# First FFN, second token group: the input product in seven block products instead of eight

**Trace summary.** How to read it: one execution, slowest core, us unless ns; L and a number is a source line. 1 busy time by engine, 2 the same in 40 slices (tenths; PEclk the granted TensorE clock), 3 DMA queues, 4 the chain that set the end, 5 groups by cost and what they waited for, 6 DMA issues and landing times.

```text
span 1541.7 us, 25178 instructions; the slowest of 8 cores (1522.0 to 1541.7 us)
## 1 busy us (share of the span) xinstructions
PE 1452.6 (94%) x9341; PEld 863.5 (56%) x9410; DVE 846.9 (55%) x1223; ACT 558.3 (36%) x875; POOL 133.1 (9%) x246
## 2 busy tenths in 40 slices
PE   2999999999999999999999899999899999899995
PEld 1666666544444567756654464444788765344454
DVE  0243324564113466762376487248788536799456
ACT  1221112253111365562126466112555311555334
POOL 2001111001011000000000001000000011001000
PEclk9999999999999999999999999999999999999998
DMA  9999999779669787669575965738365597466822
GB/s 203 164 166 188 202 179 197 129 120 217 97 96 173 119 227 180 161 137 155 108 170 110 256 183 126 162 65 177 58 136 107 130 184 134 72 125 127 186 68 97
DMA packets 94904, 227.08 MB, mean 147 GB/s; under 512 B 10768, under 2 KB 36112, under 8 KB 94608
## 3 DMA queue, kind: packets, MB, share of 16 engines
q0 software_dynamic: 37072, 126.93, 51.5%
q1 hardware_dynamic: 57136, 96.40, 20.3%
q10 hardware_dynamic: 576, 2.14, 0.4%
HBM read 299.64 MB, written 40.11 MB: 220 GB/s over the span
## 4 chain that ended last, share of the span: by engine, by line
PE 79%; DMA 8%; DVE 5%; issue 4%; ACT 3%; SPq 1%; POOL 0%; DVEq 0%; ACTq 0%; POOLq 0%
PE ps L391 55%; PE ps L488 16%; PE ps L737 4%; DMA VS<-R 3%; PE ps L616 3%; DMA ring<-w_ada 2%; DMA XS<-w_ada 1%; DVE VB L1122 1%; DVE VB L1125 1%; DVE R L1122 1%; PE ps L409 1%; DVE hB L1122 1%; DMA XS<-tp_dr 1%; ACT scr L804 1%; ACT L804 1%
## 5 line engine op out<-in xcount | busy, mean ns | idle before, releaser
L391 PE MATMUL ps<-R,ring 128*128 128x348 bf16 (+1 forms) x2229 | 382.5, 331 | 9.1 <-DMA ring<-ffn_w_in 5.4
L391 PEld LDWEIGHTS ps<-R,ring 128*128 128x128 bf16 x2240 | 218.4, 98 | 167.3 <-issue 9.6
L391 PE MATMUL ps<-hB,ring 128*128 128x512 bf16 x1311 | 295.8, 383 | 11.7 <-ACT scr L804 5.8
L391 PE MATMUL ps<-hA,ring 128*128 128x348 bf16 x1824 | 277.6, 311 | 6.2 <-ACT scr L804 3.5
L804 ACT ACTIVATE scr<-ps 128x1024 f32<-128x1024 f32 (+3 forms) x174 | 141.6, 814 | 378.6 <-PE ps L391 335.8
L391 PEld LDWEIGHTS ps<-hA,ring 128*128 128x128 bf16 x1824 | 176.0, 97 | 101.3 <-issue 7.9
L391 PEld LDWEIGHTS ps<-hB,ring 128*128 128x128 bf16 x1344 | 131.8, 99 | 170.2 <-issue 18.3
L1122 DVE TENSOR_TENSOR R<-ps,scr 128x1024 bf16<-128x1024 f32 (+2 forms) x64 | 69.5, 1096 | 196.8 <-PE ps L391 159.1
L804 ACT ACTIVATE scr<-VB 128x1044 f32<-128x1044 f32 (+3 forms) x56 | 51.5, 919 | 304.7 <-DVE VB L1125 115.5
L1125 DVE SCALAR_TENSOR_TENSOR VB<-ps,modT,XS 128x1044 f32<-128x1044 f32 (+4 forms) x48 | 44.6, 931 | 87.8 <-PE ps L391 59.8
L1728 POOL DMA_DIRECT2D ring<-ffn_w_in x88 | 47.0, 538 | 464.6 <-PE ps L391 241.0
(11 more groups left out here) (221 smaller groups left out, 1662.2 us busy)
## 6 DMA issues: line engine op xcount, KB each, us to landing
ring<-ffn_w_in POOLq DMA_DIRECT2D x88, 512.0 KB, 8.2
ring<-w_in POOLq DMA_DIRECT2D x40, 512.0 KB, 9.5
ring<-ffn_w_out POOLq DMA_DIRECT2D x48, 352.0 KB, 9.4
XS<-tp_dr SPq DMA_DIRECT2D x48, 288.0 KB, 4.6
ring<-w_ada POOLq DMA_DIRECT2D x18, 512.0 KB, 11.6
tp_dr<-VS SPq DMA_DIRECT2D x32, 288.0 KB, 10.3
XS<-x_b SPq DMA_DIRECT2D x16, 512.0 KB, 11.0
VS<-R SPq DMA_DIRECT2D x128, 64.0 KB, 6.8
```

The lines of the kernel that those rows point to most:

```text
L391: ins = e.matmul(o, lt, rt[:, c0:c0 + n], start=(k == 0), stop=(k == nk - 1))
```

**Old kernel.**

| what | value |
|---|---|
| median of the runs | 1540.47 us (1539.85 to 1673.58) |
| profiled execution, its own time | 1543.25 us |
| its span on the slowest core (core 2) | 1541.7 us |
| spans of the eight cores | 1522.0 to 1541.7 us |
| TensorE busy | 1452.6 us (94%) |
| VectorE busy | 846.9 us (55%) |
| ScalarE busy | 558.3 us (36%) |
| chain of waits | TensorE 79%, DMA 8%, VectorE 5% |

**Reference program.**

```python
def swiglu(h, w_in, w_out):
    gt, up = jnp.split(h @ w_in, 2, axis=-1)          # (T, 1024) @ (1024, 2 * 2816)
    return (jax.nn.silu(gt) * up) @ w_out

# decoder_layer
h = x * (1 + sc1) + sh1
x = layer_norm(DN_ALPHA * x + FFN_RES * gt1 * swiglu(h, ffn1_w_in, ffn1_w_out), ln1_g, ln1_b)
h = x * (1 + sc2) + sh2
m, new_conv, new_pool = hybrid_mixer(h, conv_prev, pool_prev, ...)
x = layer_norm(DN_ALPHA * x + gt2 * m, ln2_g, ln2_b)
h = x * (1 + sc3) + sh3
x = layer_norm(DN_ALPHA * x + FFN_RES * gt3 * swiglu(h, ffn2_w_in, ffn2_w_out), ln3_g, ln3_b)
```

**Modification.** f1b goes through the seven-product routine that f2a and f2b use, with its token sums in the buffer XS, its weight sums in VS and one token sum in place in `hB`. As these buffers are taken during f1b, other work moves: the convolution state is loaded into `hB` and summed during f1a; the pooling state is loaded and summed during o1a, where f1b's token sums and first weight sums are formed too; the load of the pooling weights, the first fold load and the first three residual feeds come after f1b's last product; the folds start two output blocks later and go two or three to a block.

```diff
-            def __init__(self, g, hh, tbuf, other, xb, yb, cb):
+            def __init__(self, g, hh, tbufs, other, xb, yb, cb):
...
+        thirds = lambda base: [base[:, i * 2088:(i + 1) * 2088] for i in range(3)]
+        Q1 = Quad(GB, h_t["b"], [xs_bf[:, 4176:6224], xs_bf[:, 0:2048], xs_bf[:, 2048:4096]], h_t["a"], ([0], [1]), [2], [3])
...
-            return u < 2 or u % 2 == 0 or st == "f2b" and u == FC - 1
+            return u < 2 or u % 2 == 0 or st != "f2a" and u == FC - 1
+
+        FOLDS = [(), (), (0, 1), (2, 3), (4, 5, 6), (7, 8, 9), (10, 11, 12), (13, 14, 15)]
...
 # TensorE
-            ffn_in(GB, "f1b", "0b", hook_f1b)
+            winograd(GB, Q1, "f1b", "0b", lambda u: bg.step(1) if paced("f1b", u) else None)
             bg.drain()
             def hook_o1b(oc):
-                if oc:
-                    fold_step(2 * oc)
-                    fold_step(2 * oc + 1)
...
+                for n in FOLDS[oc]:
+                    fold_step(n)
...
 # ScalarE
             def h0b(c):
+                V.wait_ge(e, ("scs", KC - 1))
...
-            ffn_in(GB, "f1b", [(V, ("sum", "1a"))], lambda j: bg.step(1))
+            winograd(Q1, "f1b", "1a", lambda u: bg.step(1) if paced("f1b", u) else None)
...
 # VectorE, f1a
+                if j >= 15:
+                    sample_conv_state(j - 15)
+                if j == FC - 1:
+                    sample_conv_state(KC - 1)
...
 # VectorE, o1a
+                if oc == 4:
+                    A.wait_ge(e, ("h", "0b", 3))
+                    token_sum(Q1, "f1b", 1)
+                if oc in (4, 5):
+                    for c in range(4 * oc - 16, 4 * oc - 12):
+                        sample_pool_state(c)
+                if oc == 6:
+                    A.wait_ge(e, ("h", "0b", 7))
+                    for i in (2, 3, 4):
+                        token_sum(Q1, "f1b", i)
+                    weight_sum("f1b", 0, 3, 2, 1, 4)
...
-            ffn_in(GB, "f1b", hook_f1b)
+            for c in range(KC):
+                V.wait_ge(e, ("sps", c))
+            winograd(GB, Q1, "f1b", lambda u: bg.step(1) if paced("f1b", u) else None)
             bg.drain()
             for oc in range(KC):
+                if oc == 2:
+                    fold_scale()
...
 # GpSimd queue
             def load_fold(half):
-                for i in range(8):
-                    V.wait_ge(e, ("poolw", i))
                 if half:
-                    for c in range(KC):
-                        V.wait_ge(e, ("sps", c))
+                    for i in range(8):
+                        V.wait_ge(e, ("poolw", i))
+                else:
+                    P.wait_ge(e, ("p", "f1b", FC - 1, 3))
...
+            def hook_o1b(oc):
+                if oc in (3, 4):
+                    load_fold(oc - 3)
...
 # SyncE queue
             for gi in range(NG):
+                if gi == 8:
+                    e.dma_start(out=sx480, in_=sconvT.rearrange("c p n -> p c n")).then_inc(*DM("sx480").mark(0, step=16))
...
-            e.dma_start(out=sx_buf(480), in_=sconvT.rearrange("c p n -> p c n")).then_inc(*DM("sx480").mark(0, step=16))
+                if c == 1:
+                    for gi in range(NG - 7, NG):
+                        DM("tw%d" % (gi % 7)).wait_ge(e, gi)
+                    e.dma_start(out=sx240, in_=spoolT.rearrange("c p n -> p c n")).then_inc(*DM("sx240").mark(0, step=16))
...
             bg.drain()
+            P.wait_ge(e, ("p", "f1b", FC - 1, 3))
             for c in range(3):
-                if c == 0:
-                    for k in range(KC):
-                        A.wait_ge(e, ("h", "0b", k))
+                if c == 1:
                     e.dma_start(out=VS[:, FO:FO + SLOT].bitcast(F32), in_=pool_w[:, :]).then_inc(*DM("s_pw").mark(0, step=16))
                 feed("o1b", x_d["b"], None, GB.W, c)
```

More of the change, by code:

```diff
@@ L200, in wsums @@
                      2: kn(VS[:, 6264:7288], 256), 3: kn(VS[:, 7288:8312], 256)}]
-        wsum = {"f2a": wsums(VS), "f2b": wsums(xs_bf)}
+        wsum = {"f1b": wsums(VS), "f2a": wsums(VS), "f2b": wsums(xs_bf)}
         snap = {"s16": [scr[0][:, 0:522], scr[0][:, 522:1044]], "s167": [scr[1][:, 0:522], scr[1][:, 522:1044]],
@@ L219, in __init__ @@
                 self.b21, self.b22 = hh[:, 4:8, 0:H], hh[:, 4:8, H:W]
-                self.t1, self.t2, self.t4 = [kn(tbuf[:, i * 2088:i * 2088 + 4 * H], H) for i in range(3)]
+                self.t1, self.t2, self.t4 = [kn(a[:, 0:4 * H], H) for a in tbufs]
                 self.t3 = self.b12
@@ L231, in split @@
                 return a.rearrange("p (t n) -> p t n", n=self.w)
-        QA = Quad(GA, h_t["a"], xs_bf, h_t["b"], ([0, 1], [2, 3]), [6, 7], [4, 5])
-        QB = Quad(GB, h_t["b"], VS, h_t["a"], ([0], [1]), [2], [3])
+        thirds = lambda base: [base[:, i * 2088:(i + 1) * 2088] for i in range(3)]
+        Q1 = Quad(GB, h_t["b"], [xs_bf[:, 4176:6224], xs_bf[:, 0:2048], xs_bf[:, 2048:4096]], h_t["a"], ([0], [1]), [2], [3])
+        QA = Quad(GA, h_t["a"], thirds(xs_bf), h_t["b"], ([0, 1], [2, 3]), [6, 7], [4, 5])
+        QB = Quad(GB, h_t["b"], thirds(VS), h_t["a"], ([0], [1]), [2], [3])
         def wblock(v):
@@ L287, in fold_src @@
         def fold_src(half):
-            o = 0 if half else FO
+            o = FO if half else 0
             return VS[:, o:o + SLOT]
@@ L292, in fold_dst @@
             return mean_sb[:, 0:1024].bitcast(BF16)[:, (n % 4) * 512:(n % 4) * 512 + 512]
-        def sx_buf(n):
-            return VS[:, 0:2 * KC * n].bitcast(F32).rearrange("p (c n) -> p c n", n=n)
+        sx480 = h_t["b"][:, :, :].rearrange("p c n -> p (c n)")[:, 0:2 * KC * 480].bitcast(F32).rearrange("p (c n) -> p c n", n=480)
+        sx240 = VS[:, 0:2 * KC * 240].bitcast(F32).rearrange("p (c n) -> p c n", n=240)
         ADA_AT = {("ma", "b", 2): 11, ("ma", "b", 4): 12, ("ma", "b", 6): 13, ("ma", "a", 0): 14, ("ma", "a", 2): 15,
@@ L576, in h_ready, with ffn_out @@
                     V.wait_ge(e, ("hpad", ln))
-            def ffn_out(g, st, fin, hook, mid=None):
+            def ffn_out(g, st, fin, hook):
                 for oc in range(KC):
@@ L587, in ffn_out @@
                             V.wait_ge(e, ("hid", fin, k))
-                        if mid is not None and k == FC // 2:
-                            mid(oc)
                         ins = mmk(bank(oc % 2, g), v[:, k, :], hid(g, k), k, FC)
@@ L762, in tensor_program @@
             bg.add(ln_stats(GA, "1a", GA.tiles))
-            def hook_f1b(j):
-                bg.step(1)
-            ffn_in(GB, "f1b", "0b", hook_f1b)
+            winograd(GB, Q1, "f1b", "0b", lambda u: bg.step(1) if paced("f1b", u) else None)
             bg.drain()
             def hook_o1b(oc):
-                if oc:
-                    fold_step(2 * oc)
-                    fold_step(2 * oc + 1)
[L775 to L780, removed]
+                for n in FOLDS[oc]:
+                    fold_step(n)
+            ffn_out(GB, "o1b", "f1b", hook_o1b)
             bg.add(ln_stats(GB, "1b", GB.tiles))
@@ L1062, in scalar_program @@
             for oc in range(KC):
-                if oc == 1:
-                    fold_step(0)
-                    fold_step(1)
                 square(GB, "o1b", oc)
-                if oc:
-                    fold_step(2 * oc)
-                    fold_step(2 * oc + 1)
+                for n in FOLDS[oc]:
+                    fold_step(n)
             bg.add(ln(GB, "1b", "ln1_b", 3, GB.tiles, [(DM("s_wo%d" % n), 12 + n) for n in range(4)] + [(V, ("lnv", "1a", 7))]))
@@ L1357, in sample_conv_state @@
             def sample_conv_state(c):
-                a3 = sx_buf(480)[:, c, :].rearrange("p (s k) -> p s k", k=30)
+                a3 = sx480[:, c, :].rearrange("p (s k) -> p s k", k=30)
                 DM("s_k").wait_ge(e, 2)
@@ L1368, in sample_pool_state @@
                 w = POOL_W[c // 2]
-                a3 = sx_buf(240)[:, c, :].rearrange("p (s k) -> p s k", k=15)[:, :, 16 - w:15]
+                a3 = sx240[:, c, :].rearrange("p (s k) -> p s k", k=15)[:, :, 16 - w:15]
                 DM("sx240").wait_ge(e, 0)
@@ L1634, in vector_program @@
                     ada(9 + oc // 2)
-            bg.add(ln(GA, "1a", "ln1_g", 3, GA.tiles, "o1a"))
[L1637 to L1644, removed]
+                if oc == 4:
[9 more added lines that the diff above has]
+                    weight_sum("f1b", 0, 3, 2, 1, 4)
+            bg.add(ln(GA, "1a", "ln1_g", 3, GA.tiles, "o1a"))
             P.wait_ge(e, ("o", "o1a", 7))
-            ffn_in(GB, "f1b", hook_f1b)
+            for c in range(KC):
+                V.wait_ge(e, ("sps", c))
+            winograd(GB, Q1, "f1b", lambda u: bg.step(1) if paced("f1b", u) else None)
             bg.drain()
             for oc in range(KC):
+                if oc == 2:
+                    fold_scale()
                 DM("xi%d" % (oc % 3)).wait_ge(e, ("o1b", oc))
@@ L1821, in gpsimd_program @@
             ffn_out(0, "o1a", lambda oc: load_ada(9 + oc // 2) if oc in (1, 3) else None)
```

(28 more changed lines are left out.)

**Predicted.** TensorE was taken to bound the kernel where the change acts: 1540.5 - 11.4 (seven products) + 1.5 (sums) + 1.5 (pooling products) + 1 (DMA) = about 1533 us, range 1526 to 1543 us.

**After the run.** New time over old: 1.0080, so slower.

The changed kernel takes 1552.15 us (median) where the kernel before took 1540.16 in the same comparison: ratio 1.0080, 95% interval 1.0057 to 1.0102. It is slower by some 12 us, where 7 us less were forecast; the range of 1526 to 1543 us doesn't hold it. Some runs of most kernels fell into a slower state, 5 to 16% longer; the medians given count them, the ratios and the differences between kernels do not.

A forecast was written before the change was run, and what follows sets the result against it.

The forecast's parts named there:

- TensorE bounds the stage, and the second FFN's stage of seven products tells the gain (11.35 us): First FFN's input product, second group: 154.84 us would become the 143.49 us of the second FFN's same group, gaining 11.35 us.
- Seven microseconds of sums on VectorE hold up the last residual by 1 to 2 us: Output product before the changed stage: four weight and three token sums between its last two residuals, costing 1 to 2 us.
- Three pooling products instead of two cost 1 to 2 us once, behind the last block: Behind the last output block: three pooling products instead of two would add a further 1 to 2 us.
- The moved state load costs nothing by itself, and 1 us is allowed for DMA: State loads and sums go where VectorE has room, at no cost; 1 us for fuller DMA queues, TensorE's weights being fetched ahead.
- The strongest way to a slower kernel: VectorE waits for the state in the first stage and the output stage starves, about 10 us each: some 1550 us.

**Why the prediction was wrong.**

The main cause of the measured outcome: two pieces of work that the change moved put 21 us of waiting and lowered clock on TensorE's path (9.4 us ahead of the changed stage, 11.5 us behind it), and the changed product gave 7.2 us. With both losses removed and the seven products kept, the kernel took 1529.62 us, 8.6 us less than before; with both kept and the eight products put back, 1561.53.

*TensorE bounds the stage, and the second FFN's stage of seven products tells the gain (11.35 us).* The first half holds: TensorE had hardly a gap in the stage before the change, and after it 5.9 us of waits in the start-up, much as its model, the second FFN's stage, had (6.4). The gain was mis-sized: it measured 7.2 us (154.84 to 147.65). The two stages do not have the same layer norm in the background, as was assumed: the model carries the last layer norm of the kernel, the first FFN's stage one that also writes the modulated input of the mixer, one more ScalarE pass of 1.24 us per channel block. Behind the start-up (counted up to a wait of 2.69 us for ScalarE that both stages have) the changed stage took 117.96 us and its model 115.21 us in the same execution, with ScalarE busy 69.4 and 60.4 us. After, by stretch (us, PE, PEld, DVE, ACT, POOL, PEclk, DMA share, GB/s), and ScalarE's additional pass in the first of the two:

```profile
322.04:440.00 117.96, 116.89 (x520) 47.55 (x521) 101.86 (x158) 69.41 (x110) 10.05 (x19) 1.00 0.58 109
1336.76:1451.97 115.21, 114.95 (x521) 48.41 (x521) 99.42 (x141) 60.39 (x102) 9.67 (x17) 1.00 0.64 126
```

```profile
L797 ACT ACTIVATE hA<-VB,modT 128x1024 bf16<-128x1024 f32 x8 | 9.9, 1240 | 0.7
```

That this pass makes the 2.8 us is argued from the trace and was not tried alone. Another 0.9 us is a longer start-up, 29.7 us against 28.8, and 0.5 us is the model itself, which took 144.04 us in this execution and 143.49 in the one the forecast used. On three of the eight cores the stage was 1.2 to 1.6 us longer still: on these the granted clock was 0.83 to 0.84 from 320 to 330 us, right behind the wait of 2.69 us, and on the other five 1.00.

*Seven microseconds of sums on VectorE hold up the last residual by 1 to 2 us.* This was of the right size: the sums end at 293.5 us, 1.1 us behind the stage's start, and TensorE's first wait in the stage is 2.21 us where its model's is 1.33. These are the 0.9 us of start-up named above.

*Three pooling products instead of two cost 1 to 2 us once, behind the last block.* This is one of the two steps that failed. The mechanism was seen, but in one place only. Each of the four output blocks with three products makes TensorE wait 2.31 us: the third product writes the PSUM bank of the first, and ScalarE copies that out only after it has squared the block's residual. That is 9.2 us in all. On four of the eight cores the output stage grew by 9.9 us, on the other four, the slowest among them, by 11.4 to 11.6; there the granted clock fell after one of the waits. With the third product moved to the middle of the next block the stage took 82.88 us again, exactly as before the change. The trace ahead of the change could have told it: TensorE went from a block's second product straight to the next block, and ScalarE began to copy the block's two products out 1.75 us later. Before, from a timeline of all engines:

```profile
499.98 9.66 PE L391 MATMUL ps<-R,ring 128*128 128x512 bf16 x43
...
501.73 1.07 ACT L804 ACTIVATE mean_sb<-ps 128x512 bf16<-128x512 f32 x2
```

*The moved state load costs nothing by itself, and 1 us is allowed for DMA.* This is the other step that failed. It took TensorE's weights as what DMA feeds there, and TensorE indeed waited for no weights from that stage to the mixer. What broke was a shorter chain: the writes of the convolution matrices, behind the load in its queue, free the buffers that VectorE needs, and VectorE evicts for TensorE. VectorE waited 15.30 us for a write, TensorE 7.95 us for VectorE, and the stage ahead of the changed one ended 9.4 us later.

*The strongest way to a slower kernel* (VectorE waits for the state, and the output stage starves; 10 us each, 1550 us) came out close to the time, 1552, and by its reasons only half, so the closeness is in part luck (its 9.6 us for the load is 9.9 with the profile's KB of 1024 bytes, which changes nothing): in the first stage VectorE waited for the writes behind the load and not for the state; in the output stage nothing starved, and with all its additional loads it took 82.88 us as soon as the third products were out of the way. In the same way the repaired kernel's 1529.62 us lies close to the forecast of 1533 by other terms: a smaller gain, and hardly any cost.

*That the order in the queue alone costs the time* was the first explanation of the result, and it doesn't hold either. The whole load on the same queue, issued 10 us earlier into a gap in the DMA traffic, landed in 20.4 us in place of 40.7 and cost nothing. At the late time, from a queue of its own, it took 44.4 us and cost nothing. Only a load that is slow, and that stands ahead of writes whose landing frees buffers, costs the 9 us. That it is slow because it meets a burst of weight loads is argued from the times of issue.

**What to carry to other kernels.**

When a saving needs work moved elsewhere, price each moved piece where it lands: for a load, what stands behind it in its queue and which buffers that frees; for a product, when its PSUM bank was last copied out, at every place where it repeats. A small saving on the bounding engine (5% of one stage) is lost by one wait of 2 us that comes four times. Here each of three ways kept the large load from costing anything: cut in pieces, put in a gap of the DMA traffic, or sent from a queue in which nothing waits behind it.

**What the runs showed of the hardware.**

The same load of 1920 KB took 13.7 to 23.4 us on the eight cores when it was issued ahead of a gap in the DMA traffic, and 39.6 to 41.9 us when it was issued 10 us later, behind four weight loads. Writes of 288 KB in its queue then landed after up to 37.3 us; with the load on another queue at that late time none took over 27.5 us on the profile's core and 28.2 us on any of the eight. The Trainium skill, page "DMA: Bandwidth & Descriptors", section "Queues, rings and completion order", states that SyncE and ScalarE each own one queue row with a ring on each DMA engine, that descriptors of a ring are consumed in order, and that an engine takes turns between rows; these landing times agree. The same page of the Trainium skill, section "Issuing engines are not separate DMA queues", states that issuing from several engines "will only save the time on the sequencer it takes to initiate the DMA"; here the choice of the queue alone, at the same late time, moved the next stage's start from 292.35 to 283.29 us (289.8 to 293.5 on the eight cores, and 281.5 to 283.7), so for writes behind a long load the measurement says more than that.

TensorE's granted clock fell after a single wait of 7.95 us (0.63 over the next 6 us, between the levels of 1.2 and 2.4 GHz). After the shorter waits of 2.31 us it fell in some cases and not in others: on the slowest core the 6 us around and behind the third of the four show 0.75, and both the 8 us around the fourth and the 6 us behind it 1.00, and the output stage took about 92.75 us on four cores and 94.3 to 94.5 us on the other four.
